# Two-layer hybrid decoder step with a mixture of experts: the second expert block prepared ahead of the first one's products, and GpSimd doing the block table

**Trace summary.** One profiled execution on the slowest core, in us unless ns is written; L12 is line 12 of the kernel. 1 busy time (PEld: TensorE's weight loads), 2 busy tenths in 40 slices (PEclk: granted clock), 3 DMA queues, 4 the chain that ended last, 5 costly groups with the idle time before them and its releaser, 6 DMA issues.

```text
span 1040.1 us, 14882 instructions
## 1 busy us (share of the span) xinstructions
PE 967.2 (93%) x5522; PEld 829.0 (80%) x5522; DVE 798.5 (77%) x900; ACT 616.0 (59%) x636; POOL 129.5 (12%) x138
## 2 busy tenths in 40 slices
PE   5999999479999999999889999993899999999995
PEld 4999887268888888888789998862688888888884
DVE  5367822689999999999851466328999999999997
ACT  6323612257787777777643543214578777777764
POOL 1300300100000000000600004002000000000034
PEclk9999999679999999999999999995999999999998
DMA  7950221588999999996872205117899999999957
GB/s 223 414 185 8 105 121 41 200 346 319 403 400 413 404 416 412 403 408 254 218 275 82 102 1 203 62 33 290 321 393 391 414 417 397 412 410 409 372 165 203
DMA packets 49230, 287.19 MB, mean 276 GB/s; under 512 B 8599, under 2 KB 10135, under 8 KB 36891
## 3 DMA queue, kind: packets, MB, share of 16 engines
q1 hardware_dynamic: 35327, 236.79, 58.0%
q0 software_dynamic: 13616, 49.15, 13.5%
q10 hardware_dynamic: 244, 0.65, 0.2%
HBM read 259.64 MB, written 27.19 MB: 276 GB/s over the span
## 4 chain that ended last, share of the span: by engine, by line
PE 83%; DVE 7%; DMA 4%; ACT 3%; issue 1%; POOL 1%; DVEq 0%; SPq 0%; POOLq 0%; ACTq 0%
PE ps L700 75%; PE ps L819 3%; DMA x<-yrows,slots 1%; PE ps L846 1%; DMA arena_a<-xrows,ids 1%; PE ps L797 1%; PE ps L667 1%; PE ps L1032 1%; DVE wbuf_up_r L1692 1%; DMA yrows<-arena_b 1%; POOL wbuf_up L654 1%; DMA x<-in_x_prompt 1%; DVE wbuf_gate_r L1692 1%; DVE onehot L1416 1%; ACT onehot L1081 1%
## 5 line engine op out<-in xcount | busy, mean ns | idle before, releaser
L700 PE MATMUL ps<-arena_c_r,arena_a_r 128*128 128x512 f32 x768 | 251.0, 397 | 8.0 <-DVE arena_a_r L1692 8.0
L700 PE MATMUL ps<-wbuf_gate_r,wbuf_up_r 128*128 128x256 f32 (+1 forms) x768 | 171.1, 289 | 7.1 <-DVE wbuf_gate_r L1692 2.6
L700 PEld LDWEIGHTS ps<-arena_c_r,arena_a_r 128*128 128x128 f32 x768 | 145.8, 190 | 38.4 <-DVE arena_a_r L1692 8.4
L700 PE MATMUL ps<-arena_b_r,wbuf_up_r 128*128 128x264 f32 (+1 forms) x512 | 146.0, 285 | 0.0
L700 PE MATMUL ps<-wbuf_gate_r,arena_a_r 128*128 128x512 f32 (+1 forms) x376 | 144.9, 400 | 1.1 <-ACT arena_a L1139 0.8
L700 PE MATMUL ps<-wbuf_up_r,arena_a_r 128*128 128x512 f32 (+1 forms) x376 | 141.4, 391 | 0.0
L700 PE MATMUL ps<-arena_a_r 128*128 128x512 f32 x384 | 133.2, 407 | 4.0 <-DVE arena_a_r L1692 4.0
L700 PEld LDWEIGHTS ps<-wbuf_gate_r,wbuf_up_r 128*128 128x128 f32 x768 | 130.0, 191 | 8.0 <-issue 5.0
L700 PE MATMUL ps<-wbuf_down_r,arena_a_r 128*128 128x512 f32 (+1 forms) x336 | 131.4, 391 | 0.0
L700 PE MATMUL ps<-arena_b_r,arena_a_r 128*128 128x512 f32 x384 | 126.6, 390 | 0.0
L700 PEld LDWEIGHTS ps<-arena_b_r,wbuf_up_r 128*128 128x128 f32 x512 | 98.0, 191 | 0.2
(11 more groups left out here) (264 smaller groups left out, 1812.8 us busy)
## 6 DMA issues: line engine op xcount, KB each, us to landing
wbuf_gate<-in_w_gate SPq DMA_DIRECT2D x32, 2048.0 KB, 10.1
wbuf_up<-in_w_up SPq DMA_DIRECT2D x32, 2048.0 KB, 10.3
wbuf_down<-in_w_down SPq DMA_DIRECT2D x32, 2048.0 KB, 10.3
yrows<-arena_b POOLq DMA_DIRECT2D x28, 512.0 KB, 10.6
yrows<-arena_c POOLq DMA_DIRECT2D x10, 512.0 KB, 14.1
wbuf_gate<-in_w_in_even SPq DMA_DIRECT2D x2, 2048.0 KB, 12.8
wbuf_up<-in_w_in_even SPq DMA_DIRECT2D x2, 2048.0 KB, 9.5
wbuf_down<-in_w_out_even SPq DMA_DIRECT2D x2, 2048.0 KB, 29.0
```

The lines of the kernel that those rows point to most:

```text
L700: last = pe.matmul(out, stationary[a](k), moving[b](k), start=(opens and i == 0), stop=(closes and i == len(terms) - 1))
```

**Old kernel.**

- median of 3 runs: 1044.06 us (1043.65 to 1046.62)
- profiled execution, own time: 1041.92 us
- its span in the trace: 1040.1 us
- PE busy: 967.2 us (93%), 5522 matmuls and transposes
- PEld busy (weight loads): 829.0 us (80%)
- DVE busy: 798.5 us (77%), 900 instructions
- ACT busy: 616.0 us (59%)
- POOL busy: 129.5 us (12%), 138 instructions
- chain that ended last: PE 83%, DVE 7%, DMA 4%, ACT 3%, issue 1%, POOL 1%

**Task.**

```python
pg = softmax(t @ w_rg + b_rg);  pg_top, gi = top_k(pg, 1)           # one of 4 groups
le_sel = (t @ w_re + b_re) of group gi
pe_top, ei = top_k(softmax(le_sel), 2);  pe_top /= sum(pe_top)      # two of its 4 experts
gate = one_hot(gi * 4 + ei) * (pg_top * pe_top)                     # (tokens, 16), two nonzero
hid = silu(t @ w1[e]) * (t @ w3[e])                                 # 1024 -> 512 for each expert
y = sum_e (hid * gate[:, e]) @ w2[e]                                # 512 -> 1024
x = x + y
```

**Patch.**

- Block 1's gathered rows are transposed directly behind block 0's, into PSUM banks 2 and 3, and their high and low parts go to a part of the buffer of results (`second_flat`) instead of the one all blocks share.
- The high part of block 1's gate weights goes to the second buffer of down weights, not to the ring, so that it can be written before block 0's products. The load of block 1's down weights, which used that buffer, is issued after block 1's gate product.
- VectorE splits block 1's rows and gate weights at the end of `route`, ahead of block 0's body; block 0's body no longer does it.
- The gate numbers of the first two blocks (`first_gates`) are made between the two halves of block 0's gate product, and VectorE works them out behind block 0's row split.
- The block table and the result rows move from VectorE to GpSimd, in three pieces: `block_table` behind the first two gathers, `places` in block 1, `slot_rows` in block 2. Reductions over 16 become pairwise sums, and operations with two arithmetic steps are split into two instructions. Three short VectorE operations that they need stay on VectorE, behind `token_numbers`.

```diff
+        second_flat = [arena_b_r[:, k * D:(k + 1) * D] for k in range(2)]
...
+        def own(start, *shape):
+            n = 1
+            for k in shape:
+                n *= k
+            flat = arena_c[:, 4096 + start:4096 + start + n]
+            return flat if len(shape) == 1 else flat.rearrange("p (a b) -> p a b", a=shape[0]) \
+                if len(shape) == 2 else flat.rearrange("p (a b c) -> p a b c", a=shape[0], b=shape[1])
...
+        def features(b):
+            return second_flat if isinstance(b, int) and b == 1 else xT_flat
+        def feature_bank(b):
+            return 2 if isinstance(b, int) and b == 1 else 5
+        def gate_high(b, par, g):
+            return group_of(wbuf_r[2][1], g) if isinstance(b, int) and b == 1 else ring_slot(GATE, par, g)
...
                 load_weights(l, UP, 1, experts[l][UP][1])
-                load_weights(l, DOWN, 1, experts[l][DOWN][1])
...
+                sp.wait_ge(m["h1_mm"], 4)
+                load_weights(l, DOWN, 1, experts[l][DOWN][1])
...
+            def to_two(v):
+                for k in (8, 4, 2):
+                    step(pool.tensor_tensor(v[:, :, :, 0:k], v[:, :, :, 0:k], v[:, :, :, k:2 * k], ALU.add))
+            def block_table(l):
+                pool.wait_ge(rank_in, 2 * l + 2)
+                sO = [P, MAX_OVER, NE]
+                jb = bc(jidx[:, :].unsqueeze(2), sO)
+                step(pool.tensor_tensor(ends, bc(oex.unsqueeze(1), sO), jb, ALU.subtract))
+                step(pool.tensor_tensor(holds, bc(ocs.unsqueeze(1), sO), jb, ALU.subtract))
+                step(pool.tensor_scalar(holds, holds, 0.0, None, ALU.is_gt))
+                step(pool.tensor_scalar(product[:, 0, :, :], ends, 0.0, None, ALU.is_le))
+                step(pool.tensor_tensor(holds, holds, product[:, 0, :, :], ALU.mult))
+                step(pool.tensor_scalar(ends, ends, -1.0, 1.0, ALU.mult, ALU.add))
+                step(pool.tensor_tensor(product[:, 0, :, :], holds, bc(eidx[:, :].unsqueeze(1), sO), ALU.mult))
+                step(pool.tensor_tensor(product[:, 1, :, :], holds, ends, ALU.mult))
+                to_two(product)
...
+                pool.tensor_copy(table[:, :], table_f[:, :]).then_inc(table_ok, 1)
+            def places(l):
+                sE = [P, NT, NE]
+                s2 = [P, 2, NT, NE]
+                step(pool.tensor_scalar(big, oex, NE - 1 - 1.0 / P, float(P), ALU.add, ALU.mult))
...
+                step(pool.tensor_tensor(chosen_place, sel[:, :, :, :], bc(place.unsqueeze(1), s2), ALU.mult))
+            def slot_rows(l):
+                to_two(chosen_place)
+                step(pool.tensor_tensor(slots_f[:, :, :], chosen_place[:, :, :, 0], chosen_place[:, :, :, 1], ALU.add))
...
+                pool.tensor_copy(slots[:, :, :], slots_f[:, :, :]).then_inc(slots_ok, 1)
...
                 gather_rows(0, 0)
                 gather_rows(1, 1)
-                if l == 1:
-                    pool.dma_start(g_fin, norm_final.partition_broadcast(P)).then_inc(ld_g[2], 16)
+                block_table(l)
                 def body(b, par, i, last):
                     if not last:
                         pool.wait_ge(m["xT_mm"], b + 1)
                         gather_rows(b + 2, par)
+                    if isinstance(b, int) and b == 1:
+                        places(l)
+                    if isinstance(b, int) and b == 2:
+                        slot_rows(l)
+                        if l == 1:
+                            pool.wait_ge(slots_ok, 2)
+                            pool.dma_start(g_fin, norm_final.partition_broadcast(P)).then_inc(ld_g[2], 16)
...
                 def rows_T(b, par):
                     pe.wait_ge(m["ld_x"][par], 16 * (before_x + 1))
                     for c in range(KC):
-                        last = pe.transpose(ps[:, 5 + c // 4, (c % 4) * P:(c % 4 + 1) * P],
+                        last = pe.transpose(ps[:, feature_bank(b) + c // 4, (c % 4) * P:(c % 4 + 1) * P],
                                             xg[par].rearrange("s (p c) -> s c p", c=KC)[:, c, :], ident[:, :])
                     last.then_inc(m["xT_mm"], 1)
...
-                def first_product(kind, b, par, done):
+                def first_product(kind, b, par, done, between=None):
                     lo = m["gate_lo" if kind == GATE else "up_lo"]
+                    xT_parts = [v.rearrange("p (c s) -> p c s", c=KC) for v in features(b)]
                     for g in range(2):
+                        if g and between:
+                            between()
                         pe.wait_ge(lo, 2 * b + g + 1)
+                        high = gate_high(b, par, g) if kind == GATE else ring_slot(UP, par, g)
...
                 before_x = 0
                 rows_T(0, 0)
-                first_gates(0)
-                first_gates(1)
+                rows_T(1, 1)
+                def both_first_gates():
+                    first_gates(0)
+                    first_gates(1)
...
-                    gate(b, par)
+                    gate(b, par, both_first_gates if first else None)
                     if not first:
                         hidden_T(b - 1)
-                    if not last:
+                    if not last and not first:
                         numbers(b + 2, par)
                     need(pe, m["hid"], b)
                     up(b, par)
-                    if not last:
+                    if first:
+                        numbers(2, 0)
+                    if not last and not first:
                         before_x = (b + 1) // 2 if isinstance(b, int) else i
                         rows_T(b + 1, 1 - par)
...
-                    act.copy(xT_flat[0], bank2(5)).then_inc(m["xT_hi"], 1)
+                    act.copy(features(b)[0], bank2(feature_bank(b))).then_inc(m["xT_hi"], 1)
...
-                    need(act, m["h3_mm"], 2 * b - 1 + g)
-                    act.copy(ring_slot(GATE, par, g), group_of(ebuf[GATE][par], g)).then_inc(m["gate_hi"], 1)
+                    if not (isinstance(b, int) and b < 2):
+                        act.wait_ge(m["h3_mm"], 2 * b - 1 + g)
+                    act.copy(gate_high(b, par, g), group_of(ebuf[GATE][par], g)).then_inc(m["gate_hi"], 1)
...
-                    act.wait_ge(m["h1_mm"], 2 * b + 3 + g)
+                    if isinstance(b, int) and b == 0:
+                        act.wait_ge(m["h3_mm"], 1 + g)
+                    else:
+                        act.wait_ge(m["h1_mm"], 2 * b + 3 + g)
...
                     hi_gate(0, 0, 1, g)
                 exponentials(l)
+                for g in range(2):
+                    hi_gate(1, 1, 1, g)
                 act.wait_ge(xs_st, 16 * NT * (l + 1))
-                rows_T(0)
                 for g in range(2):
                     hi_up(0, 0, 1, g)
+                rows_T(0)
+                rows_T(1)
...
-                    if not last:
+                    if not last and not first:
                         hi_gate(b + 1, 1 - par, n + 1, 0)
                         hi_gate(b + 1, 1 - par, n + 1, 1)
                         rows_T(b + 1)
+                    if not last:
                         hi_up(b + 1, 1 - par, n + 1, 0)
...
                 token_numbers(l, 0, 0)
                 token_numbers(l, 1, 1)
+                ov, ocs, oex = (c16[:, k, :] for k in range(3))
+                step(dve.tensor_reduce(ov, th, AX_X, ALU.add))
+                step(dve.tensor_tensor_scan(ocs, ov, zero16[:, :], 0.0, ALU.add, ALU.add))
+                dve.tensor_tensor(oex, ocs, ov, ALU.subtract).then_inc(rank_in, 1)
                 for g in range(2):
                     lo_group(l, GATE, 0, 0, g)
...
+                rows_T(l, 0)
...
-                rows_T(l, 0)
                 for g in range(2):
                     lo_group(l, UP, 0, 0, g)
                 gate_of_slots(l, 0, 0)
                 one_hot(l, 2, 0)
-            def block_table(l):
...
-                    if first:
-                        block_table(l)
...
-                    if first:
-                        slot_rows(l)
...
-                    if not last:
+                    if not last and not first:
                         lo_group(l, GATE, b + 1, 1 - par, 0)
                         rows_T(l, b + 1)
                         lo_group(l, GATE, b + 1, 1 - par, 1)
+                    if not last:
                         lo_group(l, UP, b + 1, 1 - par, 0)
                         lo_group(l, UP, b + 1, 1 - par, 1)
```

More of the change, by code:

```diff
@@ L204, in trunk @@
         xT_flat = [arena_a_r[:, k:k + D] for k in (2048, 3072)]
-        xT_parts = [v.rearrange("p (c s) -> p c s", c=KC) for v in xT_flat]
         act_g = arena_a[:, 4096:4608]
@@ L590, in lo_pieces, with bc @@
                                        piece_of(half_hi[1], p).bitcast(F32), ALU.subtract).then_inc(wo_lo[1], 1)
+            def bc(ap, shape):
+                return ap.to_broadcast(shape)
+            ocs, oex = c16[:, 1, :], c16[:, 2, :]
+            big, dlt = own(0, NE), own(NE, NE)
```

(64 more changed lines are left out.)

**Forecast.** The prediction took TensorE's wait for VectorE at each layer's start as the bound, and TensorE's chain alone in later blocks. Gains of about 6.3 and 6.5 us sum to -12.8 us, giving 1031.5 us, between 1027 and 1037.

**After the run.** Faster: a run takes 1.5% less time than it did.

| | before | after |
|---|---|---|
| median | 1043.86 us (1043.36 to 1046.62, 4 runs) | 1028.69 us (1026.55 to 1031.12, 4 runs) |
| ratio | | 0.9851, 95% interval 0.9835 to 0.9867 |
| span of the profiled execution | 1040.1 us | 1025.3 us (its own time 1027.10 us) |
| PE busy | 967.2 us (93%) | 964.4 us (94%) |
| DVE busy | 798.5 us (77%), 900 instructions | 787.4 us (77%), 846 |

The kernel became faster by 15.2 us, inside the forecast range. The timeline of after in layer 0 that answers to the earlier trace rows: the load that waits for the second gather, and the first matmuls of block 1, which follow block 0's last without a gap.

A forecast was written before the change was run, and what follows sets the result against it.

The forecast's parts named there:

- forecast range: Time of the whole changed kernel: between 1027 and 1037 us, with 1031.5 us predicted.
- 6.3 + 6.5 us gained: Start of each mixture of experts: block 1's gate product about 6.3 us less in layer 0, about 6.5 in layer 1.
- a gain at the start would be kept: Blocks behind the start: the chain is TensorE's alone, so the gain should be kept; sum -12.8 us.
- The forecast way to end slower: GpSimd's table: at 2.66 us a step, block 2's rows come about 25 us late per layer, giving about 1082 us.
- The milder form: GpSimd's table steps: GpSimd slowing VectorE's splits would only shrink the gain; no size given.

**Why the prediction was right, and what it mis-sized.**

**The main cause.** The changed kernel is 15.2 us faster (1043.86 to 1028.69 us) because TensorE no longer stops at the start of the second expert block in either layer. That needed both parts of the change. With only the block table and result rows moved to GpSimd the kernel took 1043.62 us against 1044.26; with only the second block's rows and gate weights prepared ahead it took 1037.90 us (both with three short VectorE operations ahead of the first weight split, which the change brings too); with both, 15.2 us less than before. VectorE makes block 0's hidden values only after block 0's up product, and in the kernel before it split block 1's rows behind them; TensorE's wait of 4.12 us in layer 0 is these three operations of VectorE:

```profile
225.64 0.75 DVE arena_a L1622
226.39 2.20 DVE wbuf_gate_r L1692
228.59 1.15 DVE arena_a_r L1692
```

Of the 8.9 us gained in layer 0 up to the end of block 1's gate product, 6.7 lie here: the wait of 4.12, the 1.04 of transposes and 1.70 of clock, less 0.12 for small matmuls that now stand there. The other 2.1 come from block 0's products, which end earlier (below). VectorE's table work stood in the time in which it would have waited for that product anyway, so that taking it away alone freed nothing. Once the split is done ahead, the table work would stand in front of block 0's hidden values and block 1's up weights, and with the rows ahead but the table left on VectorE TensorE waited 2.92 + 1.44 us for these in layer 0.

**What was right.** The forecast was a start of block 1's gate product at about 225 us, straight behind block 0's up product, at full clock, and 6.3 + 6.5 us gained. VectorE was to finish that product's weights at about 225 us; it did at 222.9 (218.41 + 4.48). The product did run without a gap, from 222.60 us and in 5.56 us, where it had taken 7.26 at a partly reduced clock (TensorE had been idle for 4.12 us before it). Later blocks kept their period of 17.96 us.

**What was mis-sized: the start of block 0's gate product.** The prediction let it begin 0.4 us later, because the transposes of block 1's rows now come first and wait for the second gather. It began 1.2 us earlier (209.88 against 211.11 us), and block 0's up product ended at 222.48 instead of 224.62 us. The gain to the end of block 1's gate product was 8.9 and 9.4 us, not 6.3 and 6.5. The forecast took the landing of the second gather (209.6 us) from the kernel before, while the three short VectorE operations put ahead of the first weight split moved it to 207.9 us. GpSimd's instruction for the first gather took 2.91 us before and 1.06 after; with the three operations moved back behind the splits it took 2.91 again, and the gate product started 2.0 us later, at 211.84 us, 0.7 us behind the kernel before and not far from the 0.4 that the forecast had. The kernel before, GpSimd and then TensorE:

```profile
200.45 2.91 POOL L618 DMA_INDIRECT arena_a<-xrows,ids  x1 [72.72 <-DVE ids L1435]
211.11 0.80 PE L700 MATMUL ps<-arena_a_r 128*128 128x512 f32 x1 [2.03 <-DVE arena_a_r L1692]
```

Some of that comes back by the clock: the first 12 matmuls of the product then took 3.39 us instead of 4.04. The rest of the surprise is clock: block 0's two products took 12.60 us against 13.51. TensorE's transposes began at 205.04 us instead of 206.72, and its granted clock was 0.67 of full over the first half of the gate product (209.88 to 213.92) and full from there, against 0.51 from 211 to 216 us before. With levels of 1.2 and 2.4 GHz that puts the rise some 2.7 us into the product instead of 4.8, about 2 us sooner (an estimate from these shares).

**What was left out: 3.5 us given back in layer 1.** The prediction assumed that a gain at the start would be kept. In layer 1 the gather of block 5 took 19.60 us to land. TensorE waited 1.84 us for it and then worked at a lower clock (granted 0.63 to 0.66 of full up to 797 us): the transposes took 1.62 us, which take 0.88 elsewhere, and the 48 matmuls behind them 12.04 us, which take 10.91. Together that is 3.7 us. The gather stood on GpSimd's queue right behind a 0.5 MB load of the final gain, which the change had moved from the start of the stage to 769.16 us, and behind a store. The DMA engines had no room there: from 755 to 800 us their busy share was 1.01 at 425 GB/s (0.99 at 390 before). With the load replaced by ones written on the chip the kernel took 1025.31 us, and this stall was gone: the same gather landed after 14.1 us. Full engines alone don't give 19.60 us either: in layer 0, without the load but at 426 to 430 GB/s, the gathers of blocks 4 and 5 landed after 14.4 and 13.6 us. Whether the load counts by its place in the queue or by what it adds to full engines wasn't separated, nor was what makes the changed kernel's runs spread over 4.6 us.

So the time fell inside the forecast range in part by luck. The starts of the two layers gave 18.3 us, not 12.8, and the stall took 3.5 back; without it the kernel took 1025.31 us, below the range's lower end of 1027 us.

**GpSimd's time was wrong, and for the table harmless.** The estimate was 7 us for the table's 19 steps, from a 128x1024 operation by size. They took from 203.84 to 217.45 us, 13.6 us, in good part because two steps of about 0.2 us were held for 2.1 us each; the gather of block 2, which needed GpSimd next, was issued at 223.92 us, so that nothing waited. The forecast way to end slower, 2.66 us for each step, did not come about; in blocks 1 and 2 single steps did take up to 4.5 us, and 8.9 us in two of the other kernels. These late steps hold back the store of results behind them to 3 us ahead of block 4's gather, which landed after 14.4 and 14.8 us where it had taken 9.3 and 10.7; nothing waited for it. With the gain's load replaced it was issued 1.0 us behind the store, landed after 17.0 us and cost TensorE about 1 us. What sets these landing times wasn't separated. The milder form, GpSimd slowing VectorE's splits, shows as well: three splits took 4.82 + 2.44 us instead of 4.49 + 2.28 while GpSimd worked through block 1's steps in layer 1.

**What to carry to other kernels.**

Before work is taken off a busy engine, look at whether it stands in a wait of that engine: there it costs nothing, until something else moves into that place. Two parts of a change can be worth nothing and 6 us alone and 15 us together, so the order of each engine has to be put together with both. Look at what a moved DMA now stands in front of: half a megabyte ahead of a needed gather went with a loss of 3.5 of the 9.4 us that this layer's start had gained. And a forecast that lands in its range is worth checking term by term: here two terms were wrong by 5.5 and 3.5 us, in opposite directions.

**What the runs showed of the hardware.**

A GpSimd instruction that reads SBUF and starts while VectorE runs a split (128x2048, two operands in SBUF, 2.28 us) is held to the end of that split, not slowed in proportion, and sometimes through several more. VectorE in the kernel without the gain's load, while GpSimd's 80-column operation of 744.05 us took 8.91 us:

```profile
743.85 2.28 DVE L1756 TENSOR_TENSOR wbuf_gate_r<-wbuf_gate,arena_b_r 128x2048 fp32r<-128x2048 f32 x1
746.05 4.49 DVE L1756 TENSOR_TENSOR wbuf_up_r<-wbuf_up,arena_c_r 128x2048 fp32r<-128x2048 f32 x2
750.45 2.29 DVE L1756 TENSOR_TENSOR wbuf_down_r<-wbuf_down,arena_a_r 128x2048 fp32r<-128x2048 f32 x1
752.65 0.69 DVE L1756 TENSOR_TENSOR arena_a_r<-ps,arena_a_r 128x512 fp32r<-128x512 f32 x1
```

It ended at 752.96 us, after four splits in a row, during the short one that reads PSUM. The same form took 0.36 us when it ran beside that PSUM split (753.04 us). In the changed kernel the same operation started as far into the same split, and was let through at its end, between two splits that followed each other without a gap (GpSimd, then VectorE):

```profile
741.92 2.30 POOL L662 TENSOR_TENSOR arena_c<-arena_c 128x80 f32<-128x80 f32 x1
741.73 2.28 DVE L1756 TENSOR_TENSOR wbuf_gate_r<-wbuf_gate,arena_b_r 128x2048 fp32r<-128x2048 f32 x1
743.93 4.82 DVE L1756 TENSOR_TENSOR wbuf_up_r<-wbuf_up,arena_c_r 128x2048 fp32r<-128x2048 f32 x2
```

Why one waits for one split and the other for four, no run shows. VectorE's next two splits took 4.82 us there instead of 4.49, so that the hold goes both ways. The Trainium skill, page "SBUF — State Buffer", section "SBUF: two separate sides", says that a VectorE operation with two SBUF inputs and a GpSimd operation that reads SBUF exclude each other for the whole instruction; the traces agree. A GpSimd memset of 1024 columns, which reads nothing, ran from 770.93 us for 0.95 us beside a split that had started at 770.65 us.

The instructions that issue gathers are held in the same way. In the kernel before, the first gather's started at 200.45 us, 0.3 us into a split, took 2.91 us and ended 1.0 us after the end of that split, beside the next one, which started at 202.33 us; in the changed kernel it started during the three short operations and took 1.06 us, though a split began 0.25 us later. A plain store that GpSimd issued 0.17 us into a split (751.80 us) took only 0.65 us. The same section of the Trainium skill says that VectorE keeps GpSimd from writing the descriptors of a DMA while it runs an operation in a two-port mode, and the page's section "Who interferes with whom" says that a `tensor_tensor`, which these splits are, did not stall a DMA. The store agrees with that, and the gathers don't; for them the measured 2.91 and 1.06 us decide.
